# First key and value product: input tile in pieces, three slots pass by pass, banks emptied unscaled

### What is the reference?

```python
def _rms(x, g):
    y = x * lax.rsqrt(jnp.mean(x * x, axis=-1, keepdims=True) + RMS_EPS)
    return y * g

h = _rms(x, ln_mix_g)
proj = h @ w_in
(gq, gk, gv, ga, gr, sq, sk, sv, nq, nkc, nvc, nks, nvs, nkw, nvw, ngate, mgate) = jnp.split(proj, ...)
log_a = jax.nn.log_sigmoid(ga @ gla_w_a2 + gla_b_a) / 16
```

### Which lines change?

The first x tile comes in one array with the gain and both weight halves of slot 0, in four transfers: gain, first weight half and tokens 0 to 255; tokens 256 to 511; tokens 512 to 1023; second weight half. The second x tile comes in two halves. Slots 0, 1 and 2 of the first product are worked pass by pass (one pass is one of the three products, over several token tiles), each pass waiting only for the parts that it reads. The warm-up products on zeros go from 12 to 9. The squares of x come later in the order of ScalarE and VectorE. The eight sums over squares go to bank 4 once it is emptied, four ahead of the last unit of the first product and four after the first unit of the value product. Banks 0 to 3 (ScalarE) and 4 to 7 (VectorE) are emptied by plain copies, and the row roots are multiplied in afterwards in SBUF: gate input and compressed keys and values by VectorE, the other keys and values by GpSimd, the branch gates in their sigmoid's scale.

```diff
         def project_keys_values_decays(block):

-            FIRST = HALF + KVA.ncols
-            first_in = at("first_in", X + 66, [P, KT + 2 * FIRST])
+            ACT_TILES = NT // 2
+            FIRST_TOKENS = KT + KVA.ncols
+            FIRST_GROUPS = ((0, 2), (2, 4), (4, NT))
+            first_in = at("first_in", X + 66, [P, FIRST_TOKENS + S + KVA.ncols])
             gT = first_in[:, 0:KT]
...
-            first_tokens, first_weights = first_halves[:, :, 0:HALF], first_halves[:, :, HALF:FIRST]
+            first_tokens = first_in[:, FIRST_TOKENS:FIRST_TOKENS + S]
+            first_weights = (first_in[:, KT:FIRST_TOKENS], first_in[:, FIRST_TOKENS + S:FIRST_TOKENS + S + KVA.ncols])
...
                 sem("n1_" + n) for n in ("one", "high", "low", "square", "added", "sums", "root"))
-            SS = bank[NT - 1][:, 512 - NT:512]
+            SUMS_BANK = ACT_TILES
+            SS = bank[SUMS_BANK][:, 512 - NT:512]
             roots = Roots("n1r", SS, stat[:, 1, 0:NT], r_key, stat[:, 3, 0:NT], D)

...
-                sp.dma_start(first_in[:, 0:KT + FIRST], w["first_half"]).then_inc(first_tokens_in, 16)
-                sp.dma_start(first_in[:, KT + FIRST:KT + 2 * FIRST], w["second_half"]).then_inc(w_loaded[slots[0].stage], 16)
-                column_tiles(1, 2)
+                for n, (a, b) in enumerate(FIRST_GROUPS):
+                    cols = slice(FIRST_TOKENS + a * P if n else 0, FIRST_TOKENS + b * P)
+                    sp.dma_start(first_in[:, cols], w["first"][:, cols]).then_inc(first_in_sems[n], 16)
+                cols = slice(FIRST_TOKENS + S, FIRST_TOKENS + S + KVA.ncols)
+                sp.dma_start(first_in[:, cols], w["first"][:, cols]).then_inc(w_loaded[slots[0].stage], 16)
+                sp.dma_start(xt[1][:, 0:HALF], w["xt"][P:2 * P, 0:HALF]).then_inc(xt_in[1], 16)
+                sp.dma_start(xt[1][:, HALF:S], w["xt"][P:2 * P, HALF:S]).then_inc(second_half_in, 16)
                 slots_in(1, 2)
                 column_tiles(2, 4)
                 slots_in(2, 3)
...
                 pool.tensor_copy(onehotR[:, :], onehot[:, :]).then_inc(rel_parts, 1)
+                pool.wait_ge(r_ok, 2)
+                for t in range(NT):
+                    wait_emptied(pool, KVA, t)
+                both = kv[:, :, KV_KS:KV_GA]
+                pool.tensor_tensor(both, both, with_dim(r_key, 2, 2 * ND), ALU.mult).then_inc(kv_scaled, 1)
+                both = kv[:, WT0:NT, KV_KW:KV_NG]
+                pool.tensor_tensor(both, both, with_dim(r_key[:, WT0:NT], 2, 2 * ND), ALU.mult).then_inc(kv_scaled, 1)
...
                 pe.wait_ge(zeros, 1)
                 for _ in range(IDLE_PRODUCTS):
-                    pe.matmul(bank[NT - 1][:, :], zerob[:, :], with_dim(zerob[:, :], 1, 4), start=True, stop=True)
+                    pe.matmul(bank[SUMS_BANK][:, :], zerob[:, :], with_dim(zerob[:, :], 1, 4), start=True, stop=True)
+                def one_pass(j, kk, token_tiles, wt, xt_):
+                    part = slots[KVA.slot[j]].part
+                    for i in range(*token_tiles):
+                        t, cols = KVA.where[i]
+                        last = pe.matmul(bank[KVA.banks[i]][:, 0:cols], xt_[:, t, 2 * j + kk, :], wt[part][:, kk, 0:cols],
+                                         start=(j == 0 and kk == 0 and wt is WH and xt_ is hH), stop=False)
+                    return last
+
+                first = slots[0]
+                pe.wait_ge(first_high, 1)
+                pe.wait_ge(x_high, 1)
+                one_pass(0, 0, (0, 2), WH, hH)
+                pe.wait_ge(x_high, 2)
+                one_pass(0, 0, (2, 4), WH, hH)
                 pe.wait_ge(first_low, 1)
-                for i in range(NT):
-                    pe.wait_ge(x_low, 1 + i // 4)
-                    product_unit(pe, KVA, 0, i, hH, hL, (0,))
+                one_pass(0, 0, (0, 4), WL, hH)
+                pe.wait_ge(x_high, 3)
...
                 pe.wait_ge(x_low, 3)
-                for i in range(NT):
-                    product_unit(pe, KVA, 0, i, hH, hL, (1,))
-                second = slots[1]
-                pe.wait_ge(w_low[second.part], second.split)
-                for k in range(2):
-                    pe.wait_ge(x_low, 4 + k)
-                    for i in range(NT):
...
+                one_pass(0, 0, (4, NT), WH, hL)
+                for half in range(2):
+                    token_tiles = (4 * half, 4 * half + 4)
+                    pe.wait_ge(w_high[first.part], first.split)
+                    pe.wait_ge(x_high, 4 + half)
+                    one_pass(0, 1, token_tiles, WH, hH)
+                    pe.wait_ge(w_low[first.part], first.split)
+                    one_pass(0, 1, token_tiles, WL, hH)
+                    pe.wait_ge(x_low, 4 + half)
+                    last = one_pass(0, 1, token_tiles, WH, hL)
+                last.then_inc(w_used, 1)
+                for j in (1, 2):
+                    x_ = slots[j]
+                    for k in range(2):
+                        pe.wait_ge(w_high[x_.part], x_.split)
+                        pe.wait_ge(x_high, 2 * j + k + 4)
+                        one_pass(j, k, (0, NT), WH, hH)
+                        pe.wait_ge(w_low[x_.part], x_.split)
+                        one_pass(j, k, (0, NT), WL, hH)
+                        pe.wait_ge(x_low, 2 * j + k + 4)
+                        last = one_pass(j, k, (0, NT), WH, hL)
+                    last.then_inc(w_used, 1)
+
+                def square_sums(half):
+                    if half == 0:
+                        pe.wait_ge(one_ok, 1)
+                        pe.wait_ge(sq_added, KT - 1)
+                        wait_emptied(pe, KVA, SUMS_BANK)
+                    for t in range(4 * half, 4 * half + 4):
                         last = pe.matmul(SS[:, t:t + 1], xsum[:, t * P:(t + 1) * P], one[:, :], start=False, stop=True, skip_group_check=True)
                     last.then_inc(ss_full, 1)

-                for j in range(2, 4):
-                    for k in range(2):
-                        pe.wait_ge(x_low, 2 * j + k + 2)
-                    for i in range(NT):
-                        if j == 3 and i == 3:
-                            square_sums()
-                        if j == 3 and i == NT - 1:
-                            pe.wait_ge(roots.by_dve, 1)
-                        product_unit(pe, KVA, j, i, hH, hL)
-                product_slot(pe, GV[0], 0, hH, hL)
+                pe.wait_ge(x_low, KT + 3)
+                for i in range(NT):
+                    if i == NT - 1:
+                        square_sums(0)
+                    product_unit(pe, KVA, 3, i, hH, hL)
+                for i in range(4):
+                    product_unit(pe, GV[0], 0, i, hH, hL)
+                    if i == 0:
+                        square_sums(1)
                 for t in range(ACT_TILES, NT):
                     wait_emptied(pe, KVA, t)
                 pe.wait_ge(const_in, 16)
+                pe.wait_ge(scaled, 1)
                 for i in range(2):
                     gates_low_turned(i)
+                pe.wait_ge(scaled, 2)
                 for i in range(2):
                     compressed_turned(i)
                 product_slot(pe, GV[0], 1, hH, hL)
...
+                def first_high_part(n):
+                    a, b = FIRST_GROUPS[n]
+                    act.wait_ge(first_in_sems[n], 16)
+                    act.activation(hH[:, a:b, 0, :], first_tokens[:, a * P:b * P].rearrange("p (t c) -> p t c", c=P), ACT.Copy,
                                    scale=gT[:, 0:1]).then_inc(x_high, 1)
+
+                def second_high_part(half):
+                    act.wait_ge(second_half_in if half else xt_in[1], 16)
...
-                for j in range(1, 4):
+                for n in range(len(FIRST_GROUPS)):
+                    first_high_part(n)
+                second_high_part(0)
+                second_high_part(1)
+                high(act, 1)
+                high_part(2)
+                high_part(3)
+                square(0)
...
                 high(act, 4)
-                roots.guess(act)
-                act.wait_ge(r_ok, 2)
                 for t in range(ACT_TILES):
                     b = wait_bank(act, KVA, t)
                     n = kv_width(t)
-                    act.activation(kcn[:, t, :], b[:, 0:CMP_W], ACT.Copy, scale=r_key[:, t:t + 1])
-                    empties(act.activation(kv[:, t, 0:n], b[:, CMP_W:CMP_W + n], ACT.Copy, scale=r_key[:, t:t + 1]), KVA, t)
+                    act.copy(kcn[:, t, :], b[:, 0:CMP_W])
+                    empties(act.copy(kv[:, t, 0:n], b[:, CMP_W:CMP_W + n]), KVA, t)
                 high(act, 5)
+                roots.guess(act)
                 act.wait_ge(const_in, 16)
                 act.copy(identb[:, :], const("ident"))
...
                     act.wait_ge(kc_turned, i + 1)
                     act.copy(kcv[:, i * HALF:(i + 1) * HALF], bank[6 + i][:, :]).then_inc(kcv_ok, 1)
                 high(act, 7)
```

(134 more changed lines are left out.)

11 lines of the change are left out of this document (1 added, 10 removed).

### Where does the old version spend its time?

One profiled execution on the slowest core, in us unless ns is written; L12 is line 12 of the kernel. 1 busy time (PEld: TensorE's weight loads), 2 busy tenths in 40 slices (PEclk: granted clock), 3 DMA queues, 4 the chain that ended last, 5 costly groups with the idle time before them and its releaser, 6 DMA issues.

```text
span 504.7 us, 6870 instructions; the slowest of 8 cores (502.9 to 504.7 us)
## 1 busy us (share of the span) xinstructions
PE 492.4 (98%) x2518; PEld 406.2 (80%) x2522; DVE 371.3 (74%) x511; ACT 316.4 (63%) x458; POOL 104.7 (21%) x59
## 2 busy tenths in 40 slices
PE   7999998999999999999899999999999999999997
PEld 4998876788888888778788878888887677888885
DVE  3876799795524603949878777679898899989992
ACT  3946895896320133342252568798997679988880
POOL 1000000000005446666433119950000000000000
PEclk9999999999999999999999999999999999999999
DMA  7962756999234121352171349969899999999951
GB/s 217 319 220 77 190 166 155 300 269 331 99 98 101 49 79 45 97 156 83 28 178 47 83 79 276 314 223 298 280 294 336 326 341 339 308 340 331 324 180 42
DMA packets 30659, 101.17 MB, mean 200 GB/s; under 512 B 5649, under 2 KB 6161, under 8 KB 30626
## 3 DMA queue, kind: packets, MB, share of 16 engines
q1 hardware_dynamic: 30626, 100.74, 64.6%
HBM read 99.08 MB, written 0.60 MB: 198 GB/s over the span
## 4 chain that ended last, share of the span: by engine, by line
PE 77%; DVE 10%; ACT 6%; DMA 4%; issue 2%; SPq 0%; DVEq 0%; ACTq 0%
PE bank L303 58%; PE bank L1626 3%; PE bank L1643 2%; DVE wl L280 2%; ACT wh L268 2%; DMA stage<-w_gr 2%; DMA xt<-xt 2%; PE bank L1596 2%; DVE la L1037 1%; PE bank L319 1%; PE bank L1225 1%; DVE ge L1030 1%; DVE la L1024 1%; PE bank L1600 1%; PE bank L1934 1%
## 5 line engine op out<-in xcount | busy, mean ns | idle before, releaser
L280 DVE TENSOR_TENSOR wl<-stage,wh 128x1024 fp32r<-128x1024 f32 (+1 forms) x125 | 148.8, 1226 | 28.8 <-ACT wh L268 28.2
L268 ACT CAST wh<-stage 128x1024 fp32r<-128x1024 f32 (+1 forms) x140 | 141.9, 1045 | 33.7 <-PE bank L303 32.4
L303 PE MATMUL bank<-wh,hH 128*128 128x512 f32 (+3 forms) x272 | 105.2, 387 | 4.4 <-DVE wl L280 2.6
L303 PE MATMUL bank<-wh,hL 128*128 128x512 f32 (+3 forms) x272 | 102.1, 375 | 0.0
L303 PE MATMUL bank<-wl,hH 128*128 128x512 f32 (+3 forms) x272 | 102.0, 375 | 0.0
L280 POOL TENSOR_TENSOR wl<-stage,wh 128x1024 fp32r<-128x1024 f32 x30 | 72.5, 2435 | 28.3 <-ACT wh L268 27.2
L303 PEld LDWEIGHTS bank<-wh,hH 128*128 128x128 f32 x272 | 51.2, 188 | 15.4 <-DVE wl L280 4.6
L266 POOL TENSOR_TENSOR wh<-stage,one 128x1024 fp32r<-128x1024 f32 x15 | 28.4, 1896 | 153.6 <-PE bank L303 153.6
L303 PEld LDWEIGHTS bank<-wl,hH 128*128 128x128 f32 x272 | 51.1, 188 | 8.7
L303 PEld LDWEIGHTS bank<-wh,hL 128*128 128x128 f32 x272 | 51.2, 188 | 6.5 <-issue 0.2
L303 PE MATMUL bank<-hH,wh 128*128 128x512 f32 x128 | 51.3, 401 | 0.0
(11 more groups left out here) (341 smaller groups left out, 861.1 us busy)
## 6 DMA issues: line engine op xcount, KB each, us to landing
stage<-w_up SPq DMA_DIRECT2D x32, 512.0 KB, 17.7
stage<-w_down SPq DMA_DIRECT2D x32, 512.0 KB, 18.7
stage<-w_mg SPq DMA_DIRECT2D x24, 512.0 KB, 7.5
stage<-w_gv SPq DMA_DIRECT2D x8, 512.0 KB, 18.2
stage<-w_gk SPq DMA_DIRECT2D x8, 512.0 KB, 6.5
stage<-w_sk SPq DMA_DIRECT2D x8, 512.0 KB, 3.7
stage<-w_sv SPq DMA_DIRECT2D x8, 512.0 KB, 3.6
table<-bias_rev SPq DMA_DIRECT2D x8, 512.0 KB, 5.4
```

The lines of the kernel that those rows point to most:

```text
L268: ins = eng.copy(dst, src)
L280: eng.tensor_tensor(WL[x_.part][:, :, 0:n], staged(x_), WH[x_.part][:, :, 0:n].bitcast(F32), ALU.subtract).then_inc(w_low[x_.part], 1)
L303: last = pe.matmul(dst, lhs, rhs, start=(j == 0 and n == 0), stop=(j == g.nslots - 1 and n == 5))
```

### How long did it take before?

| | before |
|---|---|
| median of 3 runs | 506.7 us (506.34 to 535.25) |
| the profiled execution's own time | 506.47 us |
| its span on the slowest core (core 6) | 504.7 us |
| spans of the 8 cores | 502.9 to 504.7 us |
| granted TensorE clock | 0.999 to 1.000 of full speed |
| PE busy | 492.4 us (98% of the span) |
| VectorE, ScalarE, GpSimd busy | 371.3, 316.4, 104.7 us |
| DMA | 101.17 MB, mean 200 GB/s |

### What was predicted before the run?

The prediction took TensorE to bound the kernel where the change acts (23.47 of 23.50 us busy), so only earlier time could be won: 506.7 - 2.3 (lead) + 0.3 (later loss) = 504.7 us, range 503.3 to 506.9 us.

### What happened to the run time?

The kernel now needs 1.5% more time.

The change makes the kernel slower: 514.45 us (median of 4 runs, 513.38 to 553.78) against 506.69 us, a ratio of 1.0148 with a 95% interval of 1.0124 to 1.0173 (runs in which some cores show a lower granted clock and a longer span, the 553.78 us among them, are left out of this and every later ratio). Predicted were 504.7 us.

What follows compares the result with a forecast made beforehand.

Steps and rivals of the forecast that it cites:

- VectorE's low part of the gate input: Ahead of the gates: GpSimd's multiplications delay it to about 51 us, one microsecond before the gates need it.
- the start of the multiplications: GpSimd after the root chain: gate input scaled near 43.8 us, then GpSimd's multiplications add 4 us.
- The strongest way to the other side: At the gates: GpSimd's multiplications, awaited by VectorE in order, push gates and VectorE-bound stretch back about 3 us beyond the lead; 507.5 us.
- The lead at the start: TensorE's first products: smaller first transfers let them start 1.9 us earlier; the third x tile limits the lead to 2.3 us.
- A first product at 5.0 us: TensorE's start: the first pass needs only two high parts, so it starts near 5.0 instead of 6.89 us.
- products on the third x tile from 14.2 us: Third k-step on TensorE: can start at about 14.2 instead of 16.54 us, once the tile's high part is made.
- the lead survives to the end, less 0.3 us: Later stages: the 2.3 us lead survives, less 0.3 us lost from 56 to 100 us, where VectorE is busy 39.01 of 44 us.

### Why was the prediction wrong?

The prediction said 504.7 us, between 503.3 and 506.9; the kernel takes 514.45 us where the one before takes 506.69 us.

- **Main cause: a queue order.** The change gives GpSimd two multiplications of the keys and values by the row roots of the norm. The prediction took them to start when the roots are ready, near 43.8 us, and to take 4 us, so that VectorE's low part of the gate input would be ready at about 51 us, one microsecond ahead of the gates' products on TensorE. The multiplications take 3.15 us (1.90 and 1.25), less than that, but they stand last in GpSimd's work, behind a wait for the one-hot table of the relative bias, which lands at 50.3 to 53.1 us. VectorE waits for them ahead of its sums of squares (12.85 us on core 0), the low part of the gate input stands behind those in VectorE's order, so that it is ready at 61.7 us on core 0; TensorE waits 9.2 us there, 6.0 us on the least hit core. With these multiplications put ahead of GpSimd's wait, and nothing else moved, the ratio to before fell from 1.0148 to 1.0001; with the table's transfer split into 96 rows and 1 row, and the order left, it fell to 1.0000; the same two multiplications (by ones) at the same place in GpSimd's order, put into the kernel before, made that slower by 0.73% (0.45 to 1.00%). The unchanged kernel took 512.80 and 513.73 us in another session, where the one before took 506.5. The step that failed is the start of the multiplications: durations were added up from 43.8 us on, and what GpSimd was waiting for was not read, although in the kernel before it waits 47.2 us for that table, until 50.0 us.
- **The strongest way to the other side was the right one and too small.** It said that these multiplications, which VectorE waits for in order, push the gates back by about 3 us beyond the lead, 507.5 us: the right wait, priced by their duration alone. The stall was 6.0 to 9.2 us, of which the lead of 1.7 us has to be taken off; by the medians of the cores the gates' products started 5.7 us late (60.1 against 54.4 us). TensorE's clock came on top: on core 0 it was granted 0.50 (1.2 GHz) from the wait until 3.7 us of work after it, 9 products in the time of 18. At a fixed instruction further on (ScalarE's exponential of the chunk ends) the kernel was 6.7 us late, 89.74 against 83.03 us, nearly all of the 6.9 us by which the profiled span grew; so what came after the wait, the clock included, added about 1 us to the 5.7.
- **The lead at the start was right in kind.** A first product at 5.0 us was predicted, 4.47 us measured on core 0 (6.89 on core 6 before); products on the third x tile from 14.2 us, 14.56 measured; a lead of 2.3 us, 1.7 us by the medians of the cores at the transposes of the gate input (45.65 against 47.34 us).
- **That the lead survives to the end, less 0.3 us, failed as well, in a way that the stall hid.** With GpSimd's multiplications ahead of its wait and ordered behind VectorE's two, which removes both waits of TensorE, the ratio to before is 1.0005 (0.9988 to 1.0022), not 0.996. One part is VectorE: while GpSimd multiplied, VectorE's two multiplications took 2.00 and 2.27 us instead of 0.29 and 1.22, and TensorE waited 1.0 us; with GpSimd held back until they had ended, they took 0.29 and 1.22 us again. The other part is the spread of the cores. A core without trouble then kept its lead (core 4: span 502.8 us against 504.4, and over the runs the fastest core took 502.3 us against 503.3), but the slowest took 505.3 us against 504.5. In the profiled run one core did 5.5 us of its first products at half the clock after a wait of 2.6 us for tokens, and another waited 4.85 us on ScalarE for weights; these two had spans of 505.6 and 505.3 us and set the time. The sum reckoned one core's path at a clock that was taken as given.
- **What stays open.** The start half alone, with the old emptying, was not run. Its effect is known from two kernels that differ in it, with GpSimd's multiplications ahead of its wait in both: 1.3 us at the exponential of the chunk ends, 2.1 us by the spans of cores 4 to 7. What the lower clock after the wait costs by itself was not measured. How often nine warm-up products are too few, and whether the late weights come from standing behind the table's transfer, was not tried.

### What carries over to other kernels?

Work handed to an idle engine starts when its queue gets there, not when its inputs are ready: before adding it, read what that engine is waiting for at that time, and put the new work ahead of waits that have nothing to do with it. Then follow what the consumer does behind its own wait in its own order, since that is how 3.15 us of work on a mostly idle engine became 9.2 us on the one that bounds the kernel. On many cores, an earlier start is worth only what the unluckiest core keeps of it.

### What did the runs show of the hardware?

- VectorE and GpSimd hold each other up. VectorE's product of 128x128 elements took 2.00 us where GpSimd's 1.90 us product had started 0.05 us before it, 0.29 us otherwise, and one of 128x1024 took 2.27 instead of 1.22 us. The other way round, GpSimd's product took 2.34 us where a product of VectorE of 0.68 us had started 0.11 us before it. The Trainium skill, "SBUF — State Buffer", section "Who interferes with whom", states that a VectorE instruction with two inputs in SBUF contends with a GpSimd one that reads SBUF; its section "SBUF: two separate sides" calls the shared ports an exclusive lock held for the whole instruction. The trace agrees: the short product ended with GpSimd's first one (45.23 and 45.08 us).
- A table of 97 rows and 436.5 KB moved at 23 GB/s; as 96 rows and 1 row it was there at 35.3 to 39.8 us and not after 50 us.
- A pause of 2.6 us in TensorE's work, 6.3 us into the kernel with nine warm-up products (3.9 us) and 1.6 us of first products ahead of it, was followed by 5.5 us at a granted clock of 0.50, and one of 2.3 us in another run by a stretch at 0.63; the other cores of the first run waited 1.3 us at most at a time and stayed at 1.00.
